# Decoder layer on eight cores: the transposed input is stored once, in two parts of 256 columns, for local and strided keys

## What was changed

`xth`, `xtl`, `xwh` and `xwl` are replaced by one tile `inputs`, [part][high or low][k][256 columns]. Its first 196 columns are the window, split once and used by local queries, local values and the strided keys. The other 316 columns (60 in part 0, 256 in part 1) are loaded into `xrest` (8 x 316 columns in place of 8 x 512). The matmuls now take a core's tokens in the order window, rest; `krot` stays ordered by residue modulo 4 (of the new positions, which the tables and masks follow), so `rope_k` reads PSUM with a step of 4 elements. The strided keys' matmuls read 2 runs of 256 columns that lie 16 KB apart. ScalarE and GpSimd split the rest in 8 instructions each in place of 4. The ring has 9 slots. At the end of the strided keys 2 slots fall free in place of 4, after the local values 5 in place of 4.

```diff
--- before.py
+++ after.py
@@ -108,7 +109,7 @@
 LOW_OF = low_parts()
 
 
-RING, TURNED_SLOTS, NAT_SLOTS, LOCAL_SLOTS = 8, 4, 2, 4
+RING, TURNED_SLOTS, NAT_SLOTS, LOCAL_SLOTS = 9, 4, 2, 3
 
 
 def slot_plan():
...
@@ -125,10 +126,10 @@
         plan.append((s, before, filled[s]))
         free.append((s, n))
         if n == AT["k", STEPS - 1]:
-            free += [(t, "turned") for t in turned]
+            free += [(t, "turned") for t in turned[2:]]
         if n == AT["local", PAIRS - 1]:
 
-            free += [(t, "weighed" if t == local[2] else "local") for t in (*local[:2], local[3], local[2])]
+            free += [(t, "weighed" if t == local[-1] else "local") for t in (*turned[:2], *local)]
         if n == AT["v", KT - 1]:
             free += [(t, "nat") for t in nat]
     return plan
...
@@ -162,8 +163,16 @@
     return np.cos(ang).astype(np.float32), np.sin(ang).astype(np.float32)
 
 
-def key_tables():
-    c, s = angles(np.arange(S).reshape(KEYS, RES).T.reshape(-1))
+def keys_of(core):
+
+
+    first = window_of(core).min()
+    rest = np.arange(REST)
+    return np.concatenate([window_of(core), np.where(rest < first, rest, -1)])
+
+
+def key_tables(core):
+    c, s = angles(np.maximum(keys_of(core), 0).reshape(KEYS, RES).T.reshape(-1))
     return np.concatenate([np.vstack([c, c]), np.vstack([s, -s])], axis=1)
 
 
...
@@ -253,22 +262,23 @@
                 return sb(name, shape, dt, attention)
 
 
-            xth = at("xth", [P, KT, S], F32R)
-            xtl = at("xtl", [P, KT, S], F32R)
-
+
+            inputs = at("inputs", [P, 2, 2, KT, CW], F32R)
+
+            with ExitStack() as raw:
+                xrest = sb("xrest", [P, KT, REST], F32, raw)
             with ExitStack() as raw:
                 xnat = sb("xnat", [P, RES, D], F32, raw)
             xnat_low = at("xnat_low", [P, RES, D], F32R)
 
             xw = at("xw", [P, KT, WIN])
-            xwh = at("xwh", [P, KT, WIN], F32R)
-            xwl = at("xwl", [P, KT, WIN], F32R)
+            krot = at("krot", [P, 2, 2, S])
+            qrow = at("qrow", [ROWS, 2, CW])
 
             with ExitStack() as raw:
                 vloc_rows = sb("vloc_rows", [P, D], F32, raw)
             keytab = at("keytab", [P, 2, S])
-            krot = at("krot", [P, 2, 2, S])
-            qrow = at("qrow", [ROWS, 2, CW])
+            at("slots_end", [P, 992])
 
             coretab = at("coretab", [P, T_ALL])
             qt = at("qt", [P, 2, 2, ROWS])
...
@@ -372,6 +382,17 @@
         def rows(t):
             return t.rearrange("p (k n) -> p k n", k=2)
 
+
+        front_high, front_low = inputs[:, 0, 0, :, 0:WIN], inputs[:, 0, 1, :, 0:WIN]
+
+        def further(part, level, ks):
+
+            return inputs[:, part, level, ks, WIN if part == 0 else 0:]
+
+        def further_in(part, ks):
+            cut = CW - WIN
+            return xrest[:, ks, 0:cut] if part == 0 else xrest[:, ks, cut:]
+
         def nat_half(t, half):
             return t[:, :, half * S:(half + 1) * S]
 
...
@@ -465,7 +486,7 @@
             for n in range(AT["k", 2], AT["q", 2]):
                 load(n)
             for half in range(2):
-                sp.dma_start(xnat[:, 2 * half:2 * half + 2, :], xt_in[:, 2 * half:2 * half + 2, :]).then_inc(xt_loaded[half], 16)
+                sp.dma_start(xrest[:, 4 * half:4 * half + 4, :], xt_in[:, 4 * half:4 * half + 4, :]).then_inc(xt_loaded[half], 16)
                 if half == 0:
                     load(AT["q", 2])
             for n in range(AT["q", 2] + 1, AT["q", LOCALS + 1]):
...
@@ -559,10 +580,10 @@
                         split_half(n, k // 4)
                     if i == LOCALS and hh == 0 and k % 2 == 0:
                         pe.wait_ge(xt_low, k // 2 + 1)
-                    o = bank[:, K_BANK + hh, :]
-                    mm(o, high[:, k, cs], xth[:, k, :], start=k == 0, stop=False)
-                    mm(o, high[:, k, cs], xtl[:, k, :], start=False, stop=False)
-                    last = mm(o, low[:, k, cs], xth[:, k, :], start=False, stop=k == KT - 1)
+                    o = bank[:, K_BANK + hh, :].rearrange("p (a n) -> p a n", a=2)
+                    mm(o, high[:, k, cs], inputs[:, :, 0, k, :], start=k == 0, stop=False)
+                    mm(o, high[:, k, cs], inputs[:, :, 1, k, :], start=False, stop=False)
+                    last = mm(o, low[:, k, cs], inputs[:, :, 0, k, :], start=False, stop=k == KT - 1)
                 last.then_inc(k_ready, 1)
 
             def queries(i):
...
@@ -965,7 +986,9 @@
 
             def high_inputs(a):
                 sc.wait_ge(xt_loaded[a // 2], 16)
-                act_(xth[:, 2 * a:2 * a + 2, :], xnat[:, a, :].rearrange("p (k n) -> p k n", n=S), ACT.Copy).then_inc(xt_high, 1)
+                ks = slice(2 * a, 2 * a + 2)
+                act_(further(0, 0, ks), further_in(0, ks), ACT.Copy)
+                act_(further(1, 0, ks), further_in(1, ks), ACT.Copy).then_inc(xt_high, 1)
 
             def exps(i):
                 p, g = STEP[i]
...
@@ -1151,11 +1174,13 @@
                 if i == LOCALS and hh == 0:
                     dv.wait_ge(key_tab_in, 16)
                 dv.wait_ge(s_ready, i)
-                b = bank[:, K_BANK + hh, :]
-                cos, sin = keytab[:, 0, :], keytab[:, 1, :]
-                tt(krot[:, hh, 0, :], b, cos, ALU.mult)
-                tt(krot[HALF:, hh, 1, :], b[0:HALF, :], sin[0:HALF, :], ALU.mult)
-                tt(krot[0:HALF, hh, 1, :], b[HALF:, :], sin[HALF:, :], ALU.mult).then_inc(k_terms, 1)
+
+                b = bank[:, K_BANK + hh, :].rearrange("p (j r) -> p r j", r=RES)
+                cos, sin, by_cos, swapped = (t.rearrange("p (r j) -> p r j", r=RES) for t in (
+                    keytab[:, 0, :], keytab[:, 1, :], krot[:, hh, 0, :], krot[:, hh, 1, :]))
+                tt(by_cos, b, cos, ALU.mult)
+                tt(swapped[HALF:, :, :], b[0:HALF, :, :], sin[0:HALF, :, :], ALU.mult)
+                tt(swapped[0:HALF, :, :], b[HALF:, :, :], sin[HALF:, :, :], ALU.mult).then_inc(k_terms, 1)
 
             def rope_q(i):
                 dv.wait_ge(q_turned, i + 1)
...
@@ -1421,8 +1446,8 @@
             def low_inputs(a):
                 ks = slice(2 * a, 2 * a + 2)
                 pool.wait_ge(xt_high, a + 1)
-                add(xtl[:, ks, :], xnat[:, a, :].rearrange("p (k n) -> p k n", n=S), xth[:, ks, :].bitcast(F32),
-                    ALU.subtract).then_inc(xt_low, 1)
+                add(further(0, 1, ks), further_in(0, ks), further(0, 0, ks).bitcast(F32), ALU.subtract)
+                add(further(1, 1, ks), further_in(1, ks), further(1, 0, ks).bitcast(F32), ALU.subtract).then_inc(xt_low, 1)
 
             def add_local(i):
                 pool.wait_ge(k_terms, key_parts(i))
...
@@ -1493,9 +1517,11 @@
     for core in range(CORES):
         win = padded[window_of(core) + HALO + BACK]
 
-        seen = np.where(np.arange(S)[:, None] <= tokens_of(core).max(), rows_of, np.float32(0))
-        own = {"xt": seen.reshape(KEYS, RES, KT, P).transpose(3, 2, 1, 0).reshape(P, RES, D),
+        keys = keys_of(core)
+        seen = np.where(keys[:, None] >= 0, rows_of[np.maximum(keys, 0)], np.float32(0))
+        own = {"xt": seen[WIN:].reshape(REST, KT, P).transpose(2, 1, 0),
                "xnat": seen.reshape(KEYS, RES, D),
+               "key_tab": key_tables(core).reshape(P, 2, S),
                "xw": win.reshape(WIN, QUARTERS, KT // QUARTERS, P).transpose(1, 3, 2, 0), "core_tab": core_tables(core),
                "norms": norm_tables(core, win[:ROWS], ln_g[0], ln_b[0])}
         maps.append(shared | {n: np.ascontiguousarray(a) for n, a in own.items()})
```

More of the change, by code:

```diff
@@ L47 @@
 WIN = ROWS + BACK
+REST = S - WIN
 KEYS = S // RES
@@ L180, in core_tables @@
     for step in (4, 16):
-        key = np.arange(KEYS)[None, None, :] * RES + np.arange(RES)[:, None, None]
-        ok = (key <= token[:, :, None]) & ((token[:, :, None] - key) % step == 0)
+        key = keys_of(core).reshape(KEYS, RES).T[:, None, :]
+        ok = (key >= 0) & (key <= token[:, :, None]) & ((token[:, :, None] - key) % step == 0)
         masks.append(np.where(ok | ~used[:, :, None], 0, NEG).reshape(P, KEYS))
@@ L585, in queries @@
                             pe.wait_ge(xw_low, k // 4 + 1)
-                    mm(o, xwh[:, k, 0:ROWS], high[:, k, :], start=k == 0, stop=False)
-                    mm(o, xwl[:, k, 0:ROWS], high[:, k, :], start=False, stop=False)
-                    last = mm(o, xwh[:, k, 0:ROWS], low[:, k, :], start=False, stop=k == KT - 1)
+                    mm(o, front_high[:, k, 0:ROWS], high[:, k, :], start=k == 0, stop=False)
+                    mm(o, front_low[:, k, 0:ROWS], high[:, k, :], start=False, stop=False)
+                    last = mm(o, front_high[:, k, 0:ROWS], low[:, k, :], start=False, stop=k == KT - 1)
                 last.then_inc(q_ready, 1)
@@ L652, in local_values @@
                             split_half(n, k // 4)
-                        mm(o, xwh[:, k, ws], high[:, k, :], start=k == 0, stop=False)
```

(10 more changed lines are left out.)

## The computation

```python
DILATION_PAIRS = ((128, 1), (512, 4), (2048, 16))   # (window, dilation) of 3 head groups, 8 heads of 128 each

def dilated_attention(h, w_in, w_out):
    qkv = (h @ w_in).reshape(B_, S_, N_GROUPS, 3, HEADS_PER_GROUP, HEAD_DIM)
    ...
    q = rotary(qkv[:, :, :, 0], cos, sin) * (HEAD_DIM ** -0.5)
    k = rotary(qkv[:, :, :, 1], cos, sin)
    v = qkv[:, :, :, 2]
    for g, (window, dilation) in enumerate(DILATION_PAIRS):
        o, lse = dilated_window_group(q[:, :, g], k[:, :, g], v[:, :, g], window, dilation)
    ...
    w = jax.nn.softmax(jnp.stack(lses, axis=0), axis=0)
    o = jnp.sum(w[..., None] * jnp.stack(outs, axis=0), axis=0)
    return o.reshape(B_, S_, ATTN_OUT_WIDTH) @ w_out

x = layer_norm(DEEPNORM_ALPHA * x + dilated_attention(x, ...), ...)      # x is 512 x 1024, float32
x = layer_norm(DEEPNORM_ALPHA * x + conv_ffn(x, ...), ...)               # d_ff 2816
```

## Baseline

| what | before |
|---|---|
| median of 3 runs | 337.47 us |
| profiled execution, its time | 337.7 us |
| its span (slowest core) | 335.8 us, cores 333.3 to 335.8 |
| TensorE busy | 320.5 us, 95% of the span |
| VectorE busy | 203.1 us, 60% |
| ScalarE / GpSimd busy | 116.5 us, 35% / 86.6 us, 26% |
| moved by DMA | 85.24 MB, mean 254 GB/s; 316 to 344 GB/s in slices 2 to 9 of 40 |
| transfers of x^T (`xnat<-in_xt`) | 2 of 1024 KB, 25.7 us from issue to landing |
| chain that ended last | PE 66%, issue 23%, DMA 5%, DVE 2% |

### Profiler output for the unedited kernel

The page is one execution under the profiler, slowest core; times in us unless marked ns, Lnnn a source line. Parts: engine busy times, 40 slices in busy tenths (PEclk is TensorE's granted clock), DMA queues, the critical chain, the costliest instruction groups (busy, mean ns, idle before and its releaser), DMA issues.

```text
span 335.8 us, 6471 instructions; the slowest of 8 cores (333.3 to 335.8 us)
## 1 busy us (share of the span) xinstructions
PE 320.5 (95%) x2737; PEld 264.6 (79%) x2737; DVE 203.1 (60%) x353; ACT 116.5 (35%) x220; POOL 86.6 (26%) x49
## 2 busy tenths in 40 slices
PE   4979999999999999999999999999999999999992
PEld 3959967888788878888899988888658977887651
DVE  0244585889996975998598642221447775555244
ACT  2102643444124614241534732222711844333110
POOL 0020574182936384476622000000010000000001
PEclk9998999999999999999999999999999999999997
DMA  7999999998542617071529999999999999999101
GB/s 175 316 330 342 344 334 341 335 340 300 201 151 99 191 61 250 2 252 56 195 72 286 339 342 338 339 344 347 332 371 325 341 317 350 330 342 344 53 0 31
DMA packets 13291, 85.24 MB, mean 254 GB/s; under 512 B 1616, under 2 KB 2384, under 8 KB 3792
## 3 DMA queue, kind: packets, MB, share of 16 engines
q1 hardware_dynamic: 13184, 84.71, 75.3%
q10 hardware_dynamic: 80, 0.13, 0.1%
HBM read 84.58 MB, written 0.26 MB: 253 GB/s over the span
## 4 chain that ended last, share of the span: by engine, by line
PE 66%; issue 23%; DMA 5%; SPq 2%; DVE 2%; POOL 0%; POOLq 0%; ACT 0%; DVEq 0%
PE bank L563 9%; PE bank L565 9%; PE bank L564 9%; DMA ring<-in_w 5%; PE bank L711 5%; PE bank L547 4%; PE bank L719 2%; PE bank L653 2%; PE bank L587 2%; PE bank L588 2%; PE bank L654 2%; PE bank L655 2%; PE bank L586 2%; PE bank L790 2%; PE bank L577 2%
## 5 line engine op out<-in xcount | busy, mean ns | idle before, releaser
L1130 DVE TENSOR_TENSOR ring_low<-ring,wh 128x1024 fp32r<-128x1024 f32 x32 | 55.5, 1766 | 21.0 <-ACT wh L954 20.9
L563 PE MATMUL bank<-xth,wh 128*128 128x512 f32 x128 | 51.7, 404 | 0.1
L954 ACT ACTIVATE wh<-ring 128x1024 fp32r<-128x1024 f32 x48 | 48.3, 1048 | 6.8 <-DMA ring<-in_w 6.7
L564 PE MATMUL bank<-xtl,wh 128*128 128x512 f32 x128 | 50.5, 394 | 0.0
L565 PE MATMUL bank<-xth,ring_low 128*128 128x512 f32 x128 | 50.4, 394 | 0.0
L1419 POOL TENSOR_TENSOR ring_low<-ring,wh 128x1024 fp32r<-128x1024 f32 x16 | 46.2, 2910 | 10.8 <-ACT wh L954 10.8
L1433 POOL TENSOR_TENSOR krot<-krot 128x512 f32<-128x512 f32 x16 | 23.9, 1491 | 45.0 <-DVE krot L1158 45.0
L975 ACT ACTIVATE p<-p,stats 128x128 f32<-128x128 f32 (+1 forms) x24 | 9.9, 414 | 55.0 <-DVE stats L1191 55.0
L563 PEld LDWEIGHTS bank<-xth,wh 128*128 128x128 f32 x128 | 24.0, 188 | 6.1 <-issue 1.0
L565 PEld LDWEIGHTS bank<-xth,ring_low 128*128 128x128 f32 x128 | 24.0, 188 | 6.1
L564 PEld LDWEIGHTS bank<-xtl,wh 128*128 128x128 f32 x128 | 24.1, 188 | 5.0
(11 more groups left out here) (185 smaller groups left out, 634.1 us busy)
## 6 DMA issues: line engine op xcount, KB each, us to landing
ring<-in_w SPq DMA_DIRECT2D x46, 1024.0 KB, 16.5
later<-in_w SPq DMA_DIRECT2D x24, 1024.0 KB, 17.2
ring<-in_w SPq DMA_DIRECT2D x4, 512.0 KB, 17.0
xnat<-in_xt SPq DMA_DIRECT2D x2, 1024.0 KB, 25.7
xnat<-in_xnat SPq DMA_DIRECT2D x1, 2048.0 KB, 15.2
norms<-in_norms SPq DMA_DIRECT2D x1, 1921.0 KB, 17.4
ring<-in_first SPq DMA_DIRECT2D x4, 256.0 KB, 5.7
xw<-in_xw SPq DMA_DIRECT2D x4, 196.0 KB, 4.8
```

The lines of the kernel that those rows point to most:

```text
L563: mm(o, high[:, k, cs], xth[:, k, :], start=k == 0, stop=False)
L564: mm(o, high[:, k, cs], xtl[:, k, :], start=False, stop=False)
L954: act_(wh[m % SPLITS][:, hs], slot(n)[:, hs], ACT.Copy).then_inc(high_ready, 1)
L1130: tt(slot_low(n)[:, hs], slot(n)[:, hs], wh[m % SPLITS][:, hs].bitcast(F32), ALU.subtract).then_inc(low_dve, 1)
```

## On the chip

The edit saved 0.57% of the run time.

The changed kernel takes 337.03 us (median of 21 runs, 334.67 to 354.77), the kernel before 338.64 us in the same comparison. The medians contain executions in which a die was slowed down; without them the ratio is 0.9943 (95% interval 0.9926 to 0.9961), which is 1.9 us of 337. The change makes the kernel a little faster, by 0.6%.

The account below looks back on a forecast made before the run. The prediction took TensorE, busy 95% of the span, to bound the kernel. Bytes, slots and two-run operands counted 0 us, and VectorE's additional 20 us fitted its idle time: sum nearly zero, 337.3 us, range 335.6 to 340.0.

Parts of the forecast that it names:

- the bytes shorten no wait of TensorE: Ahead of x^T: TensorE's one DMA wait, 2.1 us, precedes that transfer, so 0.8 MB less (about 2.4 us) gains nothing.
- GpSimd off the path: Splitting of the inputs: ScalarE and GpSimd have less to split, off the path, so no effect on the time.
- The slots bring nothing: Weight ring: TensorE never waits for a weight chunk later on, so a ninth slot and other release bring 0 us.
- Stepped reads of PSUM: Key rotations on VectorE: 0.4 us longer each, 1.25 us per head, 20 us in all, fitting VectorE's idle time.
- the feared case: Strided keys: stepped reads cost twice the estimate, TensorE waits, near 346 us; slower by over 2% had chance 0.07.
- Two runs in the moving operand: Strided keys' matmuls: reading a moving operand in two runs should cost nothing, 0 us.

Follow-up runs that it names:

- a kernel that starts as the one before: The kernel before, with 2 of its 4 slots that fall free at the end of the strided keys given out only after the local values: ratio 1.0179.
- its three variants: The changed kernel with full x^T transfers (ratio 1.0072), with one more GpSimd subtraction at each of four x^T steps (1.0013), and with both (1.0042).

## Looking back

### Why the prediction was right in its sum, and where its steps missed

The forecast was no change, 337.3 us; measured were 337.03 us and 0.57% less than before (0.39 to 0.74%), inside the range. That the sum held is in part luck. Three of the terms that were put at 0 are not 0: the strided keys start 1.4 us sooner, the later release of two slots costs about 6 us where it was changed alone, and the ninth slot is worth about 3.5 us. They are of both signs and nearly cancel.

- **Main cause of the gain.** TensorE got from its last local keys to the first strided low product in 9.3 us in place of 10.7 us (medians of the cores), because two chains ahead of the strided keys became shorter. The first is the transfer: with 0.8 MB less of x^T the weights of the first strided keys were there at 41.9 us in place of 44.7 us (medians). With only the bytes put back, and GpSimd's work still cut, the stretch took 11.2 us, as long as on the same chip in a kernel that starts as the one before (11.2 us). The whole kernel then took 1.0072 of the time before, but that is more than the stretch explains. The step "the bytes shorten no wait of TensorE" failed. It read only waits that the profile puts down to a DMA at TensorE; this one passed through ScalarE (on core 2 idle for 3.1 us on the chunk) and VectorE, and was shown as "issue" or as a wait for the padded queries `qpad`.
- **GpSimd off the path.** The step "ScalarE and GpSimd have less to split, off the path" failed for GpSimd; it is the second chain. GpSimd's x^T subtractions of 2.4 us made an addition of VectorE, 0.41 us alone, take 2.39 and 1.75 us; on core 2 the second ends at 45.8 us, 0.3 us after GpSimd's last one. On four of the 8 cores before, the slowest among them, this chain and not the weights ended last, on two of them by 1.4 and 1.9 us. With GpSimd's work alone lengthened again, in the changed kernel, the stretch took 10.3 us. As the later of two chains decides, the two parts don't add up, and how much each is worth depends on the core and on the chip's DMA. The Trainium skill ("SBUF — State Buffer", section "Who interferes with whom") says that a VectorE operation with two SBUF inputs and a GpSimd operation that reads SBUF exclude each other for a whole instruction. The trace agrees (2.39 us against 0.41).
- **The slots bring nothing.** As a net result this nearly held, as a step it did not. Two slots given out later cost the kernel before 1.8% (1.0 to 2.6%), about 6 us, when that was changed alone; the ninth slot, taken out of the changed kernel, cost about 3.5 us. Together they leave the last stage, from the strided values to the last matmul, at 97.8 us before and 97.9 or 98.0 us after in the median core, but at 99.6 and 99.9 us on the slowest. The two costs were measured on different chips and from different kernels, so that they cancel is inferred from the stage. That TensorE had no wait for weights in the kernel before was read as slack; with two of its 18 slots back later TensorE waited up to 5.6 us on a core for results that hang on a late chunk. In the changed kernel's second trace the slowest core shows how: ScalarE waited 7.6 us for a chunk, its next results stood behind that, and TensorE waited 1.9 us for them.
- **Stepped reads of PSUM.** The forecast put 0.4 us on each rotation of keys, 20 us of VectorE, from a copy that writes SBUF with such a step. The term is 0: 686 ns before, 687 ns after. That copy writes with a step and these operations read with one; why the copy is slow was not tested. With that term the feared case (346 us) falls away too. Its sum was also too small: 30 us hold four heads and not three (four of these rotations in 110 to 140 us on core 4, where the strided matmuls run from 50 to 172 us and not from about 60). The estimated 1.25 us per head would have taken 5.0 of the 5.9 idle us, and twice that would have led to about 353 us. The Trainium skill ("SBUF — State Buffer", section "Specifications (TRN2)") gives PSUM lines of 8 bytes and, for SBUF, a penalty for each new line. If a read of PSUM paid likewise, each element at a step of 16 bytes would pay. For these VectorE operations the measurement shows none, and it decides.
- **Two runs in the moving operand.** That TensorE would read two runs of 256 columns at no cost was right: 394 ns before, 396 ns after.

How large the net gain is depends on the run: 0.57% in the first comparison, 0.22% (0.02 to 0.41%) in a second one, where one core waited 1.9 us at the end. There the three cores that waited were those that moved least between 170 and 200 us; what makes single cores late was not isolated. Nor was the changed kernel itself run on the chip of the slower DMA; that it loses more of its gain there is only argued, from last stages of 99.4 to 100.1 us in its three variants.

### What to carry to other kernels

A wait of TensorE for another engine is often a DMA's: follow it through the engine that it names before you call bytes off the path. The same holds for an engine with little to do: its operations can hold up another engine that is on the path. Where all slots of a prefetch rotation are full in the middle of a kernel, count slots over time: when each comes back can decide the end of the kernel, even where no wait is to be seen before the change. And look at the slowest core's last stage, not at the median.

### What the hardware showed that was not expected

- A VectorE addition of 136 elements with both inputs in SBUF takes 0.41 us alone and up to 2.44 us beside GpSimd's subtractions of 2.4 us; beside pieces of 0.4 to 1.3 us it took 0.5 to 1.0 us.
- A read of PSUM with a step of four float32 elements costs VectorE nothing (686 and 687 ns for 512 elements).
- Chips differ in DMA: a kernel with the start of the one before moved 311 GB/s a core in the first 80 us on one chip, the kernel before 315 on another and 318 in its first trace. The kernel before took 339.7 us on the slower one and 337.5 us on another; where in the kernel the 2.2 us lie was not traced.
